# Two heads' key products in one interleaved run, in an MLA, Mamba-2 and MoE decoder step

### What does this kernel compute?

```python
MLA_HEADS = 16
QK_NOPE = 64
KV_RANK = 256

def mla_prompt(h, w_in, q_g, kv_g, w_qb, w_kvb, w_o):
    b, l, _ = h.shape
    q_nope, q_pe, ckv, kr = mla_project(h, 0, w_in, q_g, kv_g, w_qb)
    kv = jnp.einsum('btr,rhd->bthd', ckv, w_kvb.reshape(KV_RANK, MLA_HEADS, QK_NOPE + V_DIM))
    k = jnp.concatenate([kv[..., :QK_NOPE], jnp.broadcast_to(kr[:, :, None, :], (b, l, MLA_HEADS, QK_ROPE))], axis=-1)
    q = jnp.concatenate([q_nope, q_pe], axis=-1)
    o = causal_attention(q, k, kv[..., QK_NOPE:], 0)
    return o.reshape(b, l, MLA_HEADS * V_DIM) @ w_o, ckv, kr
```

### Which lines change?

The key products of heads h and h + 1 are both made at the even head h. The two blocks of the contraction are the outer loop, and within a block the product of the even head (partitions 0 to 63 of bank 2) comes first, then that of the odd head (partitions 64 to 127). The wait for the bank comes once for two heads and asks for all earlier key copies. `k_done` still rises once for each head. At odd heads there is no key product. Nothing changes on the other engines.

```diff
@@ -850,11 +850,15 @@
             for k in range(QC):
                 m = mm(bank[h % 2][0:QK, 0:T], wqb[:, k, h * QK:(h + 1) * QK], projT[:, k, :], start=k == 0, stop=k == QC - 1)
             m.then_inc(s["q_done"], 1)
-            if h >= 2:
-                pe.wait_ge(s["k_copied"], h - 1)
-            for k in range(KC):
-                m = mm(bank[2][64 * (h % 2):64 * (h % 2) + NOPE, 0:TP], wkvb[:, k, h * P:h * P + NOPE], projT[:, QC + k, 0:TP], start=k == 0, stop=k == KC - 1)
-            m.then_inc(s["k_done"], 1)
+            if h % 2 == 0:
+                if h:
+                    pe.wait_ge(s["k_copied"], h)
+                for k in range(KC):
+                    for u in range(2):
+                        m = mm(bank[2][64 * u:64 * u + NOPE, 0:TP], wkvb[:, k, (h + u) * P:(h + u) * P + NOPE], projT[:, QC + k, 0:TP],
+                               start=k == 0, stop=k == KC - 1, skip_group_check=True)
+                        if k == KC - 1:
+                            m.then_inc(s["k_done"], 1)
             if h >= 1:
                 pe.wait_ge(s["wk_copied"], h)
             for c in range(KC):
```

### What did one profiled run look like?

One profiled execution on the slowest core, in us unless ns is written; L12 is line 12 of the kernel. 1 busy time (PEld: TensorE's weight loads), 2 busy tenths in 40 slices (PEclk: granted clock), 3 DMA queues, 4 the chain that ended last, 5 costly groups with the idle time before them and its releaser, 6 DMA issues.

```text
span 1731.1 us, 20872 instructions
## 1 busy us (share of the span) xinstructions
PE 1633.8 (94%) x8068; PEld 1036.2 (60%) x8068; DVE 446.1 (26%) x1057; ACT 260.9 (15%) x557; POOL 115.8 (7%) x195
## 2 busy tenths in 40 slices
PE   7999997799999999988889999999999999999998
PEld 4555563478888878876777544454445444554444
DVE  2233431230000035679757300010000100010113
ACT  2222231210000022324411200000001000000001
POOL 0001404100000010020000200000000100010000
PEclk9998998899999999988999999999999999999999
DMA  9755974154433573543349989999999999999998
GB/s 357 268 198 182 313 257 113 32 178 144 149 116 119 157 227 114 159 135 128 89 154 362 324 312 378 387 389 380 384 394 384 380 384 392 386 376 396 392 382 327
DMA packets 255195, 462.96 MB, mean 267 GB/s; under 512 B 13454, under 2 KB 112811, under 8 KB 251989
## 3 DMA queue, kind: packets, MB, share of 16 engines
q1 hardware_dynamic: 240544, 413.94, 67.0%
q0 software_dynamic: 12048, 46.53, 8.1%
q10 hardware_dynamic: 2512, 1.23, 0.2%
HBM read 445.97 MB, written 15.88 MB: 267 GB/s over the span
## 4 chain that ended last, share of the span: by engine, by line
PE 86%; DVE 8%; issue 2%; ACT 1%; DMA 1%; SPq 1%; POOLq 0%; POOL 0%; DVEq 0%; ACTq 0%
PE bank L1360 18%; PE bank L1021 10%; PE bank L1401 9%; PE bank L1051 9%; PE bank L1375 9%; PE bank L1413 5%; PE bank L1065 5%; PE bank L761 2%; PE bank L1099 1%; PE bank L851 1%; PE bank L798 1%; DVE ysp L2013 1%; DVE prod L2012 1%; PE bank L769 1%; PE bank L856 1%
## 5 line engine op out<-in xcount | busy, mean ns | idle before, releaser
L1360 PE MATMUL bank<-ring,hg 128*128 128x512 f32 (+1 forms) x624 | 251.8, 560 | 0.7 <-ACT hg L1683 0.7
L1360 PEld LDWEIGHTS bank<-ring,hg 128*128 128x128 f32 x624 | 118.0, 190 | 130.1 <-issue 127.7
L1051 PE MATMUL bank<-hT,ring 128*128 128x264 f32 x704 | 156.9, 386 | 0.3 <-ACT hT L1472 0.3
L1051 PEld LDWEIGHTS bank<-hT,ring 128*128 128x128 f32 x704 | 133.7, 190 | 23.4 <-issue 0.6
L2318 DVE TENSOR_TENSOR actH<-sgH,bank 128x512 f32<-128x512 f32 (+1 forms) x24 | 15.4, 643 | 456.9 <-PE bank L1360 456.9
L1401 PE MATMUL bank<-ring,turnH 128*128 128x512 f32 x256 | 116.0, 606 | 3.3 <-ACT turnH L1708 3.3
L1021 PE MATMUL bank<-hT,ring 128*128 128x264 f32 x512 | 117.4, 390 | 1.6 <-ACT hT L1472 1.3
L1021 PEld LDWEIGHTS bank<-hT,ring 128*128 128x128 f32 x512 | 98.1, 192 | 19.6 <-issue 2.1
L1375 PE MATMUL bank<-ringx,hg 128*64 128x256 f32 x832 | 93.0, 381 | 0.0
L1401 PEld LDWEIGHTS bank<-ring,turnH 128*128 128x128 f32 x256 | 47.8, 192 | 68.9 <-issue 68.0
L1065 PE MATMUL bank<-actT,ring 128*128 128x264 f32 x352 | 79.1, 386 | 0.6 <-DVE actT L1916 0.6
(11 more groups left out here) (529 smaller groups left out, 1821.8 us busy)
## 6 DMA issues: line engine op xcount, KB each, us to landing
ring<-in_moe_w_down SPq DMA_DIRECT2D x70, 1024.0 KB, 13.8
ring<-in_moe_w_up SPq DMA_DIRECT2D x59, 1024.0 KB, 12.4
ring<-in_moe_w_gate SPq DMA_DIRECT2D x55, 1024.0 KB, 12.7
ring<-in_w_ada SPq DMA_DIRECT2D x48, 1024.0 KB, 9.2
ringx<-in_moe_w_gate SPq DMA_DIRECT2D x37, 1024.0 KB, 12.3
ringx<-in_moe_w_up SPq DMA_DIRECT2D x33, 1024.0 KB, 13.4
ring<-in_ssm_w_in SPq DMA_DIRECT2D x20, 1024.0 KB, 5.3
ringx<-in_moe_w_down SPq DMA_DIRECT2D x20, 1024.0 KB, 13.1
```

The lines of the kernel that those rows point to most:

```text
L1051: m = mm(bank[2 * w + q][:, 0:T], slot8(tl)[:, k, q * P:(q + 1) * P], hT[:, k, :], start=k == 0, stop=k == DC - 1)
L1360: m = mm(bank[b_][:, 0:width], hg[:, k, 0:CAPH], w[:, kk, :], start=k == 0, stop=k == DC - 1)
```

### How fast was the old version?

| | us |
|---|---|
| median of 3 runs (1732.36 to 1737.34) | 1732.49 |
| the profiled execution's own time | 1732.69 |
| its span in the trace | 1731.1 |
| TensorE busy in the span | 1633.8 (94%) |
| VectorE busy | 446.1 (26%) |
| ScalarE busy | 260.9 (15%) |
| GpSimd busy | 115.8 (7%) |

### Did it help?

The kernel needs nearly the same time, 0.48% less.

The changed kernel takes 1726.32 us (median of 20 runs, 1723.57 to 1731.44), the kernel before 1733.24 us in the 20 runs that go with them (1731.65 to 1738.01). The ratio is 0.9952, 95% interval 0.9943 to 0.9961: 8.3 us less, between 6.8 and 9.9. The two traces have spans of 1731.1 and 1722.1 us, 9.0 us apart.

What follows compares the result with a forecast made beforehand. The prediction took TensorE to bound the head loop; eight pairs of heads saving 1.03 to 1.14 us each give 8.2 to 9.1, taken as 8.6. 1732.5 - 8.6 = 1723.9 us, range 1720.5 to 1728.5.

Steps and rivals of the forecast that it cites:

- TensorE bounds the loop: Head loop, about 79 to 164 us: TensorE is busy throughout, so time taken from it comes off the path.
- No new wait: Head loop: key copies, 0.38 us each, end well before TensorE returns to that bank; the ring's weight loads keep up.
- one that finds no partner: Key products of two heads: one unpaired record allowed, making eight records 0.99 us instead of 0.88.
- the 8.2 to 9.1: Head loop: saving in us over eight pairs of heads, at 1.03 to 1.14 us a pair; 8.6 was taken.
- Only the key products get shorter: Head loop: the forecast counted a saving only from taking the key products of 16 heads out of series, 8.6 us.
- The eight records alternate between the halves: Key products of two heads: records alternate between rows 0 to 63 and 64 to 127, two side by side, 0.88 us.
- expert products that stand in the same turns: Light expert's gate and up products: same shape and turns, 64 records in 7.06 us, 110 ns a record.
- What follows moves up whole: Behind the head loop: page loads and attention are released by it and should move up by the whole saving.
- a half-clock stretch shifts and eats the gain: Way to no gain: the shorter loop shifts a half-clock stretch, time stays at 1731 us; chance of the same 0.1.

### Why was the prediction right, and where it was wrong?

The cause of the gain is this. A key product writes 64 output rows, half of the 128. Where the products of two heads stand in one unbroken run and go to different halves of the partitions, their records run two at a time: eight take 1.01 us where four took 1.01 us. With the same products in the same turns but both heads sent to the same half, the eight took 1.87 us, and the kernel's time was 0.9979 of before (0.9966 to 0.9992) instead of 0.9952. "TensorEngine Tiling (Array Packing)" of the Trainium skill, under "Key Properties", states that different tiles can load weights and multiply in parallel; the traces agree, with two records going at the run's start, 6 to 7 ns apart, against one.

- *TensorE bounds the loop, so what is taken from it there comes off the end.* Right. It was busy for all of the loop, two heads went from 10.74 to 9.62 us, and the loop from 85.02 to 76.05, which is eight times 1.12 us. The spans differ by as much, 9.0 us (1731.1 and 1722.1). No new wait came: in the loop each piece of TensorE, the adaLN tiles from the ring too, follows the one ahead of it without a gap.
- *Eight records of key products cost 0.88 us plus one that finds no partner, 0.99 in all, so a pair of heads saves 1.03 to 1.14 us.* The size was nearly right, its grounds were not. All records find a partner; they start in pairs 0.216 us apart, and the run costs some 0.15 us more, once. Eight in pairs are 4 x 0.216 + 0.15 = 1.01 us, and sixteen took 1.88 us = 8 x 0.216 + 0.15. It is no record without a partner, for runs without any pairing pay the 0.15 us as well: the four records of one head are 4 x 0.216 + 0.15 = 1.01 us. The products alone saved 1.01 us a pair, 8.1 us in all, a little under the 8.2 to 9.1 that the prediction gave them.
- *Only the key products get shorter.* Missed, and the sum came out by some luck, because this term of 8 x 0.12 = 0.96 us made up for the one above: the odd head's transposes went from 0.34 to 0.22 us, since they now stand behind the query product and not behind a key product. With the transposes alone moved ahead of the key product in the kernel before, they took 0.22 us at every head and two heads took 10.50 us. So of the 1.12 us a pair, 4 x 0.216 = 0.86 us is two records at a time, and 0.15 + 0.12 = 0.27 us is one entry into half-row products and one exit fewer. Under "Key Properties" the same page of the Trainium skill states that a change of tiling mode drains TensorE; the 0.15 and 0.12 us are in line with it, and no run here showed what TensorE does in them.
- *The eight records alternate between the halves, and so run side by side.* The prediction took the price from expert products that stand in the same turns. The turns don't matter: with all of one head's products ahead of the other's the piece took 1.02 us and the kernel 0.9953 (0.9935 to 0.9971) of its time before.
- *1723.9 us, 8.6 us less, in a range of 1720.5 to 1728.5.* Measured 1726.32, 8.3 us less by the ratio. The gain was met within 0.3 us; the medians differ by 6.9 us, and 1726.32 is 2.4 us above the 1723.9. Both kernels' runs scatter by more than that, the longer ones with the lower clock: the changed kernel took 1723.57 us in a run with a mean granted clock of 0.974 and 1731.44 in one with 0.968, the kernel before 1732.01 us with 0.974 and 1740.62 with 0.968.
- *What follows moves up whole, unless a half-clock stretch shifts and eats the gain.* Such stretches did shift, and neither took nor gave much in the end. In the loop one fell on the same adaLN piece in both kernels, with the query product behind it, and cost 1.64 us in each (2.90 + 2.10 us before and 3.41 + 1.59 after, instead of 1.85 + 1.51). The changed kernel began the loop 0.7 us late and was 163.20 - 154.92 = 8.3 us ahead behind it, 385.62 - 373.81 = 11.8 us at the first gate and up products of the dense layer and 9.1 us at the end of the trace. So it is chance in part that the spans differ by just what the loop saved: outside it 0.7 and 2.7 us went and 3.5 came.

The half-clock stretch of the loop, before and after:

```profile
134.78 2.90 PE bank L761 x16
137.68 2.10 PE bank L851 x6
```

```profile
129.86 3.41 PE bank L761 x16
133.27 1.59 PE bank L851 x6
```

The long piece of the dense layer and the last of the chain, before and after:

```profile
385.62 156.89 PE bank L1051 x704
...
1726.74 1.28 DVE yout L2357
```

```profile
373.81 156.89 PE bank L1055 x704
...
1717.66 1.28 DVE yout L2361
```

In the Mamba layer the kernel before ran at half clock for some 6 us and at full clock after that, the changed one for the whole of some 10 us (length, PE, PEld, DVE, ACT, POOL, clock, DMA share, GB/s; before, then after):

```profile
744.00:750.00 6.00, 5.82 (x33) 5.14 (x31) 3.26 (x8) 0.38 (x2) 4.37 (x8) 0.51 0.45 101
750.00:756.00 6.00, 6.00 (x36) 5.08 (x35) 4.55 (x13) 2.59 (x4) 1.77 (x3) 1.00 0.46 93
```

```profile
735.00:745.00 10.00, 10.00 (x36) 8.56 (x35) 6.18 (x16) 3.03 (x4) 4.97 (x9) 0.53 0.58 120
```

Between the loop and the dense layer, where the lead grew, the clock from 165 to 250 us was 0.92 before and 0.98 after. That the clock made the 3.5 and the 2.7 us fits these rows and isn't shown by a run, and what sets where such a stretch falls wasn't looked into.

### What carries over to other kernels?

Products with 64 output rows cost half, but for 0.15 us once a run, when two of them that write different halves of the partitions stand in one unbroken run; with four records of each half, their order inside the run made no difference. Fewer rows and longer stretches of one half weren't tried. Price the change by the distance of records in the trace (0.216 us for two records of 256 columns together, instead of one) and count the entries into and exits out of such runs besides: each was worth 0.12 to 0.15 us here, and putting the wide products and the transposes together saves one exit without any pairing (10.50 instead of 10.74 us for two heads). The pieces of the chain, to a hundredth of a microsecond, settled what the times of whole runs of one kernel, up to 9 us apart among themselves, could not.

### What did the runs show of the hardware?

TensorE looks ahead over several records of the same half: with four records of head h ahead of those of head h + 1, two records were going within 0.1 us of the run's start, where two of the same half start 0.267 us apart, and the eight took 1.02 us. "TensorE: Matmul & The Clock Gate" of the Trainium skill, under "The mechanism" of its part on packing, speaks of a reorder window through which weight loads are pulled ahead, and says that matmuls keep to strict order; here the 1.02 us and the two records at the start show matmuls of the second head going ahead of later ones of the first, and the measurement decides.

Two records that run together needn't stream the same data. The two heads' key products do read the same blocks of the latent, but the down products of the light expert, 64 output rows and turns between the halves too, have the same weights and different blocks of 512 columns in a pair: 16 records took 3.58 us in the kernel before, where 16 records of the heavy expert's down products, 128 output rows, took 7.06:

```profile
1249.18 3.58 PE bank L1413 x16
1252.77 7.06 PE bank L1401 x16
```

Two transposes into 64 rows took 0.22 us behind a query product of 96 rows and 0.34 us behind a key product of 64, though they write 64 rows themselves: here the transposes go with the wide products. "TensorEngine Tiling (Array Packing)" of the Trainium skill, under "Restrictions", has column tiling disable the float32 transpose mode, and the 0.12 us agrees with transposes being run at full width.
